# Second block's rotary swap on VectorE instead of TensorE, and six modulation slots moved into three norms

## What was changed

The columns of `w_in_2` that make queries and keys are reordered when the arrays are laid out, so that within each 32 partitions the first 16 rows hold dimensions d and the last 16 their partners d + 32; `cos2` and `sin2` are reordered alike. The swap is then a rotation by 16 inside 32 partitions, which VectorE makes with `stream_shuffle` from SBUF into the PSUM bank that the permutation matmul wrote before. Two of the four "gm" slots of each layer become a group "in2" and two of the twenty "up2" slots a group "in1"; these are issued inside the norms "in2" of both layers and "in1" of the second, one between the sums and the spreading of the root and one behind it, with their columns after the first product that follows.

```diff
@@ -115,9 +115,11 @@
         g["norm2", l] = slots(l, 30, 32)
     for L in range(DEPTH):
         n = DEPTH + L
-        g["gm", L] = slots(n, 20, 24)
+        g["in2", L] = slots(n, 20, 22)
+        g["gm", L] = slots(n, 22, 24)
         if L < DEPTH - 1:
-            g["up2", L] = slots(n, 24, 44)
+            g["up2", L] = slots(n, 24, 42)
+            g["in1", L + 1] = slots(n, 42, 44)
     g["feed", DEPTH - 1] = slots(DEPTH, 8, 20)
     return g
 
@@ -128,7 +130,7 @@
 
 
 ADA = ada_groups()
-ADA_BANKS = {"start": (0, 2), "norm1": (3, 6), "norm2": (3, 6), "rope": (6, 7), "A": (6, 7), "B": (6, 7), "feed": (6, 7),
+ADA_BANKS = {"start": (0, 2), "norm1": (3, 6), "norm2": (3, 6), "in1": (3, 6), "in2": (3, 6), "rope": (6, 7), "A": (6, 7), "B": (6, 7), "feed": (6, 7),
              "gm": (6, 7), "up2": (6, 7)}
 ROUND = 8
 TILES2 = {0: (("q", 1), ("k", 1), ("u", 3), ("u", 2)), 1: (("q", 2), ("k", 2), ("v", 1), ("p", 3)),
@@ -148,6 +150,8 @@
 CENTRE_IN = {("q", 2): 3, ("v", 1): 2, ("u", 0): 1}
 PART2 = {"u": 0, "q": 1, "k": 2}
 OUT2_ORDER = (4, 5, 6, 3, 2, 1, 0, 7)
+HEAD2_ROWS = [32 * half + 16 * quarter + d for quarter in range(2) for half in range(2) for d in range(16)]
+SWAP2 = [(d + 16) % 32 for d in range(32)]
 
 
 def out2_place(n, c0):
@@ -292,6 +296,8 @@
 
         qk_slab(0)
         matrix((L, "v2", 0), w, 3 * POOLW, 256)
+        if L:
+            ada(("in1", L))
         qk_slab(1)
         matrix((L, "u", 1), w, 256, 256)
         qk_slab(2)
@@ -305,8 +311,7 @@
                 if i < 4:
                     matrix((L, "up2", chunk, i), a["w_mlp1_2"][L], chunk * D + i * 256, 256)
                 if not chunk and 1 <= i <= 2:
-                    for slot in ADA["gm", L][2 * i - 2:2 * i]:
-                        ada_slot(*slot)
+                    ada(("in2", L) if i == 1 else ("gm", L))
                 if i and chunk and L < DEPTH - 1:
                     at = 8 * (chunk - 1) + 2 * (i - 1)
                     for slot in ADA["up2", L][at:at + 2]:
@@ -396,7 +401,6 @@
     gl = two.take("h2_lo", [P, KT, TA], F32R)
     cos2 = two.take("axial_cos", [P, T])
     sin2 = two.take("axial_sin", [P, T])
-    perm2 = perm
     edge = two.take("edge_factors", [P, 4, 16])
     lamr = cst[:, 3:5, :].rearrange("p a (b d) -> p (a b) d", d=HD)
     stat2 = two.take("softmax_stats_2", [P, 4, 8])
@@ -557,8 +561,9 @@
                     ins.then_inc(*ada_row.up("ada", layer, j))
                     if c == 0 and rnd:
                         columns(rnd - 1)
+                    if c == len(slots) - 1:
+                        free[bk] = ada_moved.at(*slots[-1])
                     yield
-                free[bk] = ada_moved.at(*slots[-1])
             columns(len(rounds) - 1)
             yield
             free[cols] = mod_done.at(name, l)
@@ -653,7 +658,7 @@
             free[4], free[5] = h_lo.at(which, l, u[-2][1], u[-2][0]), h_lo.at(which, l, u[-1][1], u[-1][0])
 
         def norm(segs, work, which, l):
-            steps = ada_steps(which, l) if which in ("norm1", "norm2") else iter(())
+            steps = ada_steps(which, l) if (which, l) in ADA else iter(())
             if (which, l) != ("norm1", 0):
                 sums(segs, work, which, l)
                 next(steps, None)
@@ -955,7 +960,7 @@
             norm([(TC, TA, 0, 0)], work_out, "norm2", l)
             feed(l)
 
-        def attend2(L, last, segs, value_tile, swap2):
+        def attend2(L, last, segs, value_tile):
             units = units2(last)
             per = len(units) // NH2
             ring, held = 0, {}
@@ -1074,7 +1079,6 @@
 
             def extra(n):
                 nonlocal ring
-                late = []
                 for kind, m in TILES2[n]:
                     if kind == "p":
                         pool_out(m)
@@ -1092,8 +1096,6 @@
                         w = split_slab((L, "v2", m))
                         for c in range(TA // P):
                             for step in value_tile(m, c, w, 3 + ring % 3):
-                                if late:
-                                    swap2(*late.pop())
                                 yield
                             ring += 1
                         tile.note("slab", L, "v2", m)
@@ -1112,18 +1114,12 @@
                                     tensor.wait_ge(*second_half.pop(k))
                                 ins = product(bank[bk][:, 0:c1 - c0], (hi[:, k, c * P:c * P + P], lo[:, k, c * P:c * P + P]),
                                               (gh[:, k, c0:c1], gl[:, k, c0:c1]), k == 0, k == KT - 1)
-                                if k == 1 and late:
-                                    swap2(*late.pop())
                                 if k == KT - 1:
                                     ins.then_inc(*tile.up(L, "in2", part, m, seg))
                                     tile.note("slab", *slab_key)
-                                    free[bk] = moved.at(L, "in2", part, m, seg)
-                                    if part and c0:
-                                        swap_next = (part, m, bk)
+                                    free[bk] = roped.at(L, "2", part, m) if part and c0 else moved.at(L, "in2", part, m, seg)
                                 if c0 or k % 2:
                                     yield
-                        if part:
-                            late.append(swap_next)
 
             ended = []
             for s in range(len(units) + 1):
@@ -1163,11 +1159,6 @@
                     if k % 2:
                         yield
 
-            def swap2(part, n, bk):
-                swap((q_t, k_t)[part - 1][:, n, TC:TA], T, bk, (L, "2", part, n), perm2,
-                     moved.at(L, "in2", part, n, "tok"))
-                free[bk] = roped.at(L, "2", part, n)
-
             both = [(TC, TA, TC, 1), (0, TC, 0, 2)]
             if L:
                 norm(both, work2, "in1", L)
@@ -1177,20 +1168,19 @@
             w = split_slab((L, "qk", 0))
             wide([(L, "in2", 1, 0), (L, "in2", 2, 0)], w, (gh, gl), [segs, [CTX, TOK]], [1, 2, 3] if last else [0, 1, 2, 3])
             tile.note("slab", L, "qk", 0)
+            finish(held["modulation"] if L else iter(()))
             if not L:
                 spread_root("tokens", None, 0, root1, T, scaled.at("in1", 0, 0, KT - 1))
                 free[7] = dve_misc.at("tokens", KT - 1)
             tensor.wait_ge(*loaded["axial"].at())
-            free[0] = free[1] = moved.at(L, "in2", 1, 0)
-            free[2] = free[3] = moved.at(L, "in2", 2, 0)
+            free[0], free[1] = moved.at(L, "in2", 1, 0), roped.at(L, "2", 1, 0)
+            free[2], free[3] = moved.at(L, "in2", 2, 0), roped.at(L, "2", 2, 0)
             w = split_slab((L, "v2", 0))
             for n in range(TA // P):
                 for _ in value_tile(0, n, w, 4 + n % 2):
                     pass
-                if n in (1, 3):
-                    swap2(1 + n // 2, 0, 1 if n == 1 else 3)
             tile.note("slab", L, "v2", 0)
-            attend2(L, last, segs, value_tile, swap2)
+            attend2(L, last, segs, value_tile)
             outs = [(TC, TA, 1, TC)] if last else [(TC, TA, 1, TC), (0, TC, 2, 0)]
             residual(("out2",), L, (gh, gl), outs, {}, 2)
             norm([(TC, TA, TC, 1)] if last else [(TC, TA, TC, 1), (0, TC, 0, 2)], work2, "in2", L)
@@ -1204,6 +1194,7 @@
                     if (chunk, i) == (0, 0):
                         wide([(L, "up2", 0, 0), (L, "up2", 0, 1)], w, (gh, gl), [segs] * 2,
                              [0, 1] if last else [0, 1, 2, 3])
+                        finish(held["modulation"])
                     for c in range(2):
                         n = 2 * i + c
                         banks = [n % 4] if last else [2 * (n % 3), 2 * (n % 3) + 1]
@@ -1300,7 +1291,7 @@
                 root(segs, which, l)
             n = 0
             for k in range(KT):
-                if k == 1 and which in ("norm1", "norm2"):
+                if k == 1 and (which, l) in ADA:
                     finish(ada_steps(which, l))
                 for s, (x0, x1, h0, m) in enumerate(segs):
                     scalar.wait_ge(*scaled.at(which, l, s, k))
@@ -1574,9 +1565,8 @@
             both = [(TC, TA, TC, 1), (0, TC, 0, 2)]
             outs = both[:1] if last else both
             norm(both, "in1", L, gh)
-            last_group = ADA["up2", L - 1] if L else ADA["feed", DEPTH - 1]
+            last_group = ADA["in1", L] if L else ADA["feed", DEPTH - 1]
             scalar.wait_ge(*ada_col.at(*last_group[-1]))
-            scalar.wait_ge(*ada_col.at(*last_group[-2]))
             scalar.dma_start(w_pool, a["w_pool_2"][L].rearrange("g c d -> c g d")).then_inc(*loaded["pool"].up(L))
 
             def move_tile(part, n, places):
@@ -1801,7 +1791,7 @@
         scalar.dma_start(gf1[:], a["final1_cols"]).then_inc(*loaded["g1"].up())
         for l in range(DEPTH):
             first_layer(l)
-        for dst, name in ((cos2, "cos2"), (sin2, "sin2"), (perm2, "perm2"), (edge, "edge")):
```

(21 more changed lines are left out.)

## What the kernel has to compute

```python
def apply_rope(x, cos, sin):            # heads of 64; x1, x2 are the two halves of 32
    x1, x2 = x[..., :HEAD_DIM // 2], x[..., HEAD_DIM // 2:]
    return jnp.concatenate([x1 * cos - x2 * sin, x1 * sin + x2 * cos], axis=-1)

for l in range(DEPTH):
    last = l == DEPTH - 1
    sa, ca, ga, sm, cm, gm = ada_params(c_lat, w_ada[l], b_ada[l])   # silu(c) @ w_ada: 1024 x 6144
    sa_c, ca_c, ga_c, sm_c, cm_c, gm_c = ada_params(c_cx, w_ada[l], b_ada[l])
    h = modulate(rms_norm(x, g_mix[l]), sa, ca)
    hc = modulate(rms_norm(ctx, g_mix[l]), sa_c, ca_c)
    u, q, k, v = split_heads(h @ w_in[l])
    uc, qc, kc, vc = split_heads(hc @ w_in[l])
    q, k = apply_rope(q, cos, sin), apply_rope(k, cos, sin)
    ...                                  # differential attention over context + tokens, pooling
    x = x + ga * (mix @ w_out[l])
    x = x + gm * sq_relu_mlp(modulate(rms_norm(x, g_mlp[l]), sm, cm), w_mlp1[l], w_mlp2[l])
    ...                                  # the same for ctx, unless last
```

## Where the time went without the edit

| what | value |
|---|---|
| profiled execution's own time | 3537.96 us |
| its span | 3536.7 us |
| TensorE (PE) busy | 3411.4 us, 96% |
| VectorE (DVE) busy | 1259.7 us, 36% |
| ScalarE (ACT) busy | 790.7 us, 22% |
| GpSimd (POOL) busy | 1580.3 us, 45% |
| PE's share of the chain that ended last | 90% (DVE 4%, ACT 2%, POOL 2%) |
| mean granted TensorE clock | 0.983 |

### Profiler output for the unedited kernel

The page is one execution under the profiler, slowest core; times in us unless marked ns, Lnnn a source line. Parts: engine busy times, 40 slices in busy tenths (PEclk is TensorE's granted clock), DMA queues, the critical chain, the costliest instruction groups (busy, mean ns, idle before and its releaser), DMA issues.

```text
span 3536.7 us, 42932 instructions
## 1 busy us (share of the span) xinstructions
PE 3411.4 (96%) x17676; PEld 2717.8 (77%) x17676; DVE 1259.7 (36%) x2275; ACT 790.7 (22%) x1606; POOL 1580.3 (45%) x996
## 2 busy tenths in 40 slices
PE   6999999999999999999999899899999999889998
PEld 4667777788876777777778787788888888767887
DVE  4843313311159333132121664541211255541113
ACT  2243411100022434111010234330100123431111
POOL 3423366566545133664565431333333333235664
PEclk8999999999999999999999999999999999999999
DMA  6344133333234441335442210132433321114221
GB/s 199 121 148 148 45 95 101 108 95 96 84 102 127 131 133 50 97 101 161 139 143 84 82 48 26 36 109 72 139 111 101 104 63 48 48 48 143 96 96 60
DMA packets 403628, 347.88 MB, mean 98 GB/s; under 512 B 8933, under 2 KB 400869, under 8 KB 403434
## 3 DMA queue, kind: packets, MB, share of 16 engines
q1 hardware_dynamic: 395584, 337.67, 30.5%
q10 hardware_dynamic: 7850, 7.47, 0.7%
HBM read 343.01 MB, written 2.10 MB: 98 GB/s over the span
## 4 chain that ended last, share of the span: by engine, by line
PE 90%; DVE 4%; ACT 2%; POOL 2%; issue 1%; DMA 1%; ACTq 0%; DVEq 0%; POOLq 0%
PE psum L572 26%; PE psum L574 25%; PE psum L573 25%; PE psum L554 3%; PE psum L859 2%; PE psum L979 1%; PE psum L1008 1%; POOL weights_lo L515 1%; PE psum L847 1%; PE psum L791 1%; PE psum L686 1%; PE psum L834 1%; PE psum L994 1%; PE psum L836 1%; PE psum L832 1%
## 5 line engine op out<-in xcount | busy, mean ns | idle before, releaser
L512 POOL TENSOR_SCALAR weights_hi<-raw_weights 128x1024 fp32r<-128x1024 f32 (+3 forms) x496 | 498.9, 1006 | 1888.6 <-PE psum L574 1589.4
L572 PE MATMUL psum<-h_hi,weights_hi 128*128 128x512 f32 (+1 forms) x2832 | 1143.7, 404 | 38.2 <-DVE h_lo L1909 20.0
L515 POOL TENSOR_TENSOR weights_lo<-raw_weights,weights_hi 128x1024 fp32r<-128x1024 f32 (+3 forms) x496 | 1090.0, 2198 | 41.4
L574 PE MATMUL psum<-h_hi,weights_lo 128*128 128x512 f32 (+1 forms) x2832 | 1078.5, 381 | 0.0
L573 PE MATMUL psum<-h_lo,weights_hi 128*128 128x512 f32 (+1 forms) x2832 | 1073.8, 379 | 0.0
L572 PEld LDWEIGHTS psum<-h_hi,weights_hi 128*128 128x128 f32 x2832 | 538.0, 190 | 203.1 <-issue 65.8
L573 PEld LDWEIGHTS psum<-h_lo,weights_hi 128*128 128x128 f32 x2832 | 538.6, 190 | 117.8 <-issue 17.0
L574 PEld LDWEIGHTS psum<-h_hi,weights_lo 128*128 128x128 f32 x2832 | 537.2, 190 | 110.0
L572 PE MATMUL psum<-hidden_hi,weights_hi 128*128 128x512 f32 (+1 forms) x1120 | 411.6, 367 | 0.0
L573 PE MATMUL psum<-hidden_lo,weights_hi 128*128 128x512 f32 (+1 forms) x1120 | 411.3, 367 | 0.0
L574 PE MATMUL psum<-hidden_hi,weights_lo 128*128 128x512 f32 (+1 forms) x1120 | 410.8, 367 | 0.0
(11 more groups left out here) (275 smaller groups left out, 3571.0 us busy)
## 6 DMA issues: line engine op xcount, KB each, us to landing
raw_weights<-in_ada_w SPq DMA_DIRECT2D x96, 1024.0 KB, 5.3
raw_weights<-in_w_mlp SPq DMA_DIRECT2D x64, 1024.0 KB, 5.3
raw_weights<-in_w_in SPq DMA_DIRECT2D x54, 1024.0 KB, 5.4
raw_weights<-in_w_ffn_in SPq DMA_DIRECT2D x88, 512.0 KB, 5.2
raw_weights<-in_w_out SPq DMA_DIRECT2D x16, 1024.0 KB, 5.0
raw_weights<-in_w_ffn_out SPq DMA_DIRECT2D x16, 1024.0 KB, 5.2
raw_weights<-in_w_in SPq DMA_DIRECT2D x30, 512.0 KB, 4.2
raw_weights<-in_w_branch SPq DMA_DIRECT2D x24, 384.0 KB, 3.0
```

Source lines behind the costliest of these rows:

```text
L512: gpsimd.tensor_scalar(whi[:, r, c0:c1], raw[:, raw_slot, c0:c1], 1.0, 1.0, ALU.mult, ALU.mult).then_inc(*split_hi.up(*key, half))
L515: gpsimd.tensor_tensor(wlo[:, r, c0:c1], raw[:, raw_slot, c0:c1], whi[:, r, c0:c1].bitcast(F32), ALU.subtract).then_inc(*split.up(*key, half))
L572: tensor.matmul(out, sh, mh, start=first, stop=False, skip_group_check=shared)
L574: return tensor.matmul(out, sl, mh, start=False, stop=last, skip_group_check=shared)
```

## A guess before measuring

TensorE, busy 96% of the span, was taken to bound the kernel where the change acts. Sum: 3538.1 - 13.8 (swaps) - 3.3 (moved slots) + 1 (shuffles) = 3522 us, range 3513 to 3531.

## On the chip

The kernel needs nearly the same time, 0.3% less.

The kernel after takes 3525.55 us (median of 7 runs, 3523.48 to 3527.67), the one before 3536.31 us (7 runs, 3532.93 to 3538.46). The ratio is 0.997 with a 95% interval of 0.9958 to 0.9982: 10.8 us faster. The profiled executions span 3524.2 and 3536.7 us.

The account below looks back on a forecast made before the run.

Parts of the forecast that it names:

- The swap matmuls: In the rotations, 16 swaps removed from TensorE at 0.86 us each: 13.8 us off.
- The rotations on VectorE: 16 added VectorE shuffles, 0.7 us each, 11 us in all, nearly none on the path; 1 us allowed.
- about half busy: In the attention, VectorE's load, given with the claim that nearly none of 11 us of shuffles is on the path.
- VectorE would no longer wait behind TensorE's other work: In the rotations, VectorE's wait for the swap matmul goes; support for the 1 us allowance, no separate size.
- The six moved slots: Six modulation slots, 1.0 us each, leave the dense MLP; three norms pay 0.9 us each; 3.3 us gained.
- The charge for the slot ahead of the root's spread: In a norm, this slot outlasts its 0.68 us gap and pushes the spread and VectorE's chain by about 0.4 us.
- a lift of the clock: In the norms, shorter TensorE idle may raise the clock; counted as nothing because VectorE paces that stretch.
- The strongest way to the other side: Shuffle of 3 us ahead of softmax combine; TensorE waits 2 us at 14 rotations, slots gain nothing: 3552 us; slower 0.04.

## Review

### Why the time landed inside the range, above the forecast

The forecast was 3522 us with a range of 3513 to 3531; the kernel takes 3525.55 us, 10.8 us faster than before instead of 16. The direction was right and the range held the time. One step of the sum was mis-sized by a wide margin; another came out somewhat better than forecast, so that part of the closeness is luck. "The attentions" below are the stretches of both layers from the first score matmul to the sums of squares of the norm that follows, each from one trace.

**The swap matmuls: 13.8 us off TensorE.** As work this was right. Four of the 16 swaps lie outside the attentions. The two of layer 0 saved 1.7 us there, which is 2 x 0.86. With VectorE's rotation left out on both sides, layer 0's attention took 275.1 us with its six swaps and 269.9 without them, and 5.2 us is 6 x 0.86. In both layers together it was 8.8 us (495.1 against 486.3) of the 10.3 that 12 x 0.86 makes.

**The rotations on VectorE would hardly be on the path, 1 us allowed.** This is the step that failed. With the rotations changed and the modulation slots left alone the kernel took 3531.66 us, 5.4 us under before, where 12.8 us had been forecast for that half of the change. The attentions became 4.5 us shorter (498.0 to 493.5 us) instead of 10.3. The 5.8 us that are missing divide, by the stretches, into three parts:

- 2.5 us goes with the length of the rotation on VectorE. With the product with the cosines left out of each rotation the attentions took 491.0 us instead of 493.5. That product takes 1.06 us on average, the added shuffle 0.69 us; the shuffle alone was not taken out.
- 1.8 us is VectorE work that the swaps used to hide. What is left of the rotation then cost 4.7 us without swaps (491.0 against 486.3), and the old rotation, which is longer (2.4 against 2.1 us), 2.9 us with them (498.0 against 495.1).
- 1.5 us is missing even with no rotation on VectorE (10.3 - 8.8). All of it is in layer 1. There TensorE waited 2.1 us for ScalarE's moves of the maps without swaps and 1.3 us with them, so 0.8 us of the swaps filled a wait that has nothing to do with the rotation; the rest was not traced.

Single traces of layer 1 differ by 1 us for the same attention, in layer 0 by 0.1 us. Layer 0 alone says the same more sharply: it lost 5.2 us of swaps and became 1.0 us shorter (275.8 to 274.8). The cosines' product accounts for 2.2 us (274.8 to 272.6), old work come to light for 2.0 (2.7 without swaps, 0.7 with them), and nothing is missing without rotations.

The main cause is therefore that VectorE's rotations, which stand in its order between the steps of the softmax, pace TensorE in parts of the attention once TensorE's own filler goes. Leaving the rotations out of the changed kernel took the attentions from 493.5 to 486.3 us and the kernel from 3525.55 to 3515.00 us; of these 10.6 us, 3.4 lie outside the attentions and are not explained by the rotations. That VectorE was only "about half busy" in the attention said nothing about this: its average was low, and the few rotations fell where TensorE waits next, for the bank of a key tile (4.0 us of waits in the trace after, none before) and for ScalarE's moves of the softmax maps ahead of the value products (5.7 us, from 3.5 before).

**Giving the bank back early gained nothing in the form that was tried.** With the shuffled tile put into SBUF and the bank given back as soon as ScalarE had moved it out, the bank waits vanished and the time stayed at 3526.91 us, as waits for the maps grew from 5.7 to 9.7 us. That fits a VectorE that is late for both. But that kernel's product with the sines also became slower (1.1 us on average against 0.70), and the granted clock in its attentions was 0.01 lower, so a cleaner way to free the bank might keep part of the 4 us; this was not tried.

**VectorE would no longer wait behind TensorE's other work.** The wait for the swap did go: 14.9 us of VectorE's idle time before. But a wait of VectorE that ends in the same order of instructions is not time won for TensorE. At the key tile of head 2 VectorE starts to rotate right behind a reduction of 1.76 us, before and after; the swap had been made during that reduction. So nothing was saved there, and the shuffle came on top.

**The six moved slots: 3.3 us gained.** Against the kernel with the rotations changed alone, moving the slots gave 5.0 us by the ratios and 4.6 us by the stretches: more than forecast, though the intervals of the ratios are too wide to call 3.3 wrong. A slot in the MLP costs 1.0 us, so 6 us left; the forecast charged the norms 0.9 us each. The charge for the slot ahead of the root's spread goes with the granted clock: where TensorE ran at the lower of its two levels (granted clock 0.50 of full speed, 1.2 GHz) the slot took 1.93 us instead of 1.07 and pushed the spread by 1.4 us. In the kernel with no rotation, which has the same norm, the clock stayed at 1.00 and the spread ended 0.9 us sooner than before, with the slot ahead of it. The forecast counted a lift of the clock as nothing, as VectorE paces that stretch; yet from the first sum to the next product this norm took 9.61 us before, 11.05 after at a mean granted clock of 0.59 behind the sums, and 8.95 in the execution at full clock. So that term is not nothing run by run; its mean over many runs was not measured. Putting both slots behind the spread gave 3526.29 us against 3525.55 us, no difference that can be measured.

**The strongest way to the other side, a shuffle of 3 us with waits of 2 us at most rotations,** did not happen: the shuffle takes 0.69 us, and the three bank waits are 1.15 to 1.6 us long. But it named the right mechanism, VectorE's rotation ahead of the softmax steps: 5.8 us over 12 rotations, 0.5 us each, did not come off, most of it by this.

### What to carry to other kernels

Work taken off the busiest engine is worth its full time only where that engine's next need is already met. Before a forecast of "n instructions x their cost", look at each place where the engine next waits on a bank or a buffer and ask how long ago it was given back; where the two just meet, the gain turns into a wait. Another buffer can merely move that wait while the engine that feeds both stays late: here 4.0 us of waits for a bank became 4.0 us of waits for the maps. A partner engine that is half busy on average can still pace the other when its extra steps stand in its order ahead of what the other waits for.

### What was not expected of the hardware

A VectorE product with both inputs in SBUF had a long tail beside GpSimd's weight splits. VectorE's product of the key tiles with the cosines in the kernel after (ns min/median/max):

```profile
L1957 DVE TENSOR_TENSOR k<-k,axial_cos x8: 681/753/2647, 2025.7 to 3053.6; 128x512 f32<-128x512 f32 x8
```

The sum that reads one input from PSUM took 692 ns in all 16 cases. The Trainium skill, "SBUF — State Buffer", section "SBUF: two separate sides", says that a VectorE instruction with two SBUF inputs and a GpSimd instruction that reads SBUF take an exclusive lock on a shared port pair, for the whole instruction, and that the other waits until it is free. The trace agrees in kind: GpSimd's splits read the raw weights from SBUF, their second step takes 2.2 us on average, and the longest product, 2.65 us, is its own 0.68 and 1.97 more. And moving the sine product's input from PSUM to SBUF raised its mean from 0.70 to 1.1 us; no run here took GpSimd's work away to prove it.

The granted clock in a norm is not the same from run to run: the same 16 matmuls of a slot took 1.93 us in one execution and 1.07 us in another, and the stretch of one norm from sums to spread took 7.78 us in one and 5.43 in another. Layer 1's attention took 218.8, 219.7 and 218.7 us in three kernels that differ nowhere in it. Differences of 1 to 2 us between single traces, in a norm or in a stretch where the clock falls, are not evidence.
